# A hybrid layer on eight cores: weight loads moved to ScalarE's queue, gate rows by broadcast loads, no 128x128 mask, and the first tile's corner step at the beginning of its step

**Profiler page.** How to read it: one execution, slowest core, us unless ns; L and a number is a source line. 1 busy time by engine, 2 the same in 40 slices (tenths; PEclk the granted TensorE clock), 3 DMA queues, 4 the chain that set the end, 5 groups by cost and what they waited for, 6 DMA issues and landing times. The chain is left out here.

```text
span 1036.7 us, 15343 instructions; the slowest of 8 cores (1025.0 to 1036.7 us)
## 1 busy us (share of the span) xinstructions
PE 902.8 (87%) x5434; PEld 774.8 (75%) x5434; DVE 639.2 (62%) x1251; ACT 481.7 (46%) x1037; POOL 273.5 (26%) x572
## 2 busy tenths in 40 slices
PE   5997959989999999999945657799879899999986
PEld 4786748778878888888932535688868899998875
DVE  4783668577876796778536673444437855555473
ACT  4474635555565555654146352332335644444331
POOL 4800464255544554575301230000000000000001
PEclk9998979999999999979956667999999999999999
DMA  7346122531232222322017303000009566666601
GB/s 210 113 118 180 53 56 75 166 98 55 77 116 86 75 75 50 104 61 78 6 30 196 94 1 143 1 1 1 1 3 332 184 185 182 197 210 188 198 21 41
DMA packets 53947, 105.11 MB, mean 101 GB/s; under 512 B 22508, under 2 KB 23788, under 8 KB 53488
## 3 DMA queue, kind: packets, MB, share of 16 engines
q1 hardware_dynamic: 53872, 104.13, 33.3%
HBM read 94.28 MB, written 9.83 MB: 100 GB/s over the span
## 5 line engine op out<-in xcount | busy, mean ns | idle before, releaser
L569 PE MATMUL pre_h<-pre_x_hi,pre_w_lo 128*128 128x512 f32 (+1 forms) x440 | 185.9, 423 | 19.1 <-DVE pre_w_lo L1019 10.7
L571 PE MATMUL pre_h<-pre_x_hi,pre_w_hi 128*128 128x512 f32 (+1 forms) x440 | 166.0, 377 | 0.0
L570 PE MATMUL pre_h<-pre_x_lo,pre_w_hi 128*128 128x512 f32 (+1 forms) x440 | 165.3, 376 | 0.0
L2296 DVE TENSOR_TENSOR tail_w_lo<-early_w_raw,tail_w_hi 128x1024 fp32r<-128x1024 f32 x84 | 101.6, 1223 | 60.9 <-ACT tail_w_hi L2215 60.9
L2215 ACT ACTIVATE tail_w_hi<-early_w_raw 128x1024 fp32r<-128x1024 f32 x84 | 87.6, 1056 | 58.1 <-PE tail_low_ps L2157 29.7
L569 PEld LDWEIGHTS pre_h<-pre_x_hi,pre_w_lo 128*128 128x128 f32 x440 | 85.3, 194 | 38.0 <-DVE pre_w_lo L1019 11.5
L1019 DVE TENSOR_TENSOR pre_w_lo<-pre_w_raw,pre_w_hi 128x1024 fp32r<-128x1024 f32 x55 | 73.0, 1329 | 64.5 <-ACT pre_w_hi L795 64.5
L2155 PE MATMUL tail_low_ps<-tail_xT_hi,tail_w_lo 128*128 128x256 f32 x352 | 100.5, 285 | 1.2 <-DVE tail_xT_lo L2349 1.2
L2156 PE MATMUL tail_low_ps<-tail_xT_lo,tail_w_hi 128*128 128x256 f32 x352 | 100.3, 285 | 0.0
L2157 PE MATMUL tail_low_ps<-tail_xT_hi,tail_w_hi 128*128 128x256 f32 x352 | 100.3, 285 | 0.0
L571 PEld LDWEIGHTS pre_h<-pre_x_hi,pre_w_hi 128*128 128x128 f32 x440 | 85.0, 193 | 15.6
(11 more groups left out here) (344 smaller groups left out, 2064.0 us busy)
## 6 DMA issues: line engine op xcount, KB each, us to landing
early_w_raw<-w_tail SPq DMA_DIRECT2D x84, 512.0 KB, 4.2
pre_w_raw<-w_in SPq DMA_DIRECT2D x55, 512.0 KB, 4.4
pre_x_raw<-xT SPq DMA_DIRECT2D x32, 256.0 KB, 5.7
scratch_blocks_L<-pre_L SPq DMA_DIRECT2D x12, 256.0 KB, 2.4
scratch_hT<-pre_lat_out SPq DMA_DIRECT2D x8, 256.0 KB, 6.0
lat_kv<-scratch_hT SPq DMA_DIRECT2D x4, 512.0 KB, 7.9
tail_affine<-affine SPq DMA_DIRECT2D x2, 1024.0 KB, 9.2
lat_w_raw<-w_uq SPq DMA_DIRECT2D x3, 512.0 KB, 7.3
```

Source lines behind the costliest of these rows:

```text
L569: pe.matmul(acc, w_lo[:, slot, ws], x_hi[:, k, cols], start=(k == 0), stop=False)
L570: pe.matmul(acc, w_hi[:, slot, ws], x_lo[:, k, cols], start=False, stop=False)
L571: op = pe.matmul(acc, w_hi[:, slot, ws], x_hi[:, k, cols], start=False, stop=(k == KD - 1))
L2296: dve.tensor_tensor(w_lo[:, u % RING], w_raw[:, u % RAW], w_hi[:, u % RING].bitcast(F32), ALU.subtract).then_inc(w_lo_done, 1)
```

**Timings so far.**

- median of 3 runs: 1058.32 us (1049.69 to 1062.08)
- the profiled execution: 1038.43 us, span 1036.7 us on its slowest core
- busy, share of the span: TensorE 87%, VectorE 62%, ScalarE 46%, GpSimd 26%
- prefix: about the first 500 us
- TensorE busy in 0 to 500 us: 456.90 us
- granted clock in 75-100, 125-150, 425-450, 450-475 us: 0.86, 0.73, 0.88, 0.85
- granted clock in the other stretches of 25 us up to 500: 1.00
- VectorE's idle time before the weights' low half (whole run): 64.5 us, for ScalarE's high half
- ScalarE's idle time before the weights' high half: 20.5 us, for the weights' transfer

**Reference program.**

```python
h = x @ w_in                                   # 2048 x 1024, times 1024 x 2760
q, k, v, z, b, a, c_q, c_kv, k_r = jnp.split(h, IN_SPLITS, axis=-1)
qkv = jax.nn.silu(causal_dwconv(jnp.concatenate([q, k, v], -1), conv_w))
beta = sigmoid(b);  g = -exp(a_log) * softplus(a + dt_bias)
g = jnp.cumsum(chunks(g), axis=-1)
decay = jnp.exp(jnp.where(tri_incl, g[..., :, None] - g[..., None, :], -jnp.inf))
lower = jnp.where(tri_strict, jnp.einsum('nbhid,nbhjd->nbhij', k_beta, k) * decay, 0.0)
sol = lax.linalg.triangular_solve(lower + jnp.eye(CHUNK), rhs, left_side=True, lower=True, unit_diagonal=True)
attn = jnp.where(tri_incl, jnp.einsum('nbhid,nbhjd->nbhij', q, k) * decay, 0.0)
# then a scan over the chunks: v_new, the outputs and the state
```

**Modification.** Weights are loaded by issues on ScalarE's queue, each one point after the low half that frees its buffer, and one more load goes out at the start. The running gate sums of a block are also made as rows (one more product), copied, stored to HBM and read back by a broadcast load for each tile into a double buffer; the broadcast product with ones and its GpSimd operation are gone, and with them waits around the bank b3. L is made with the unmasked decay; the part above the diagonal is dropped inside the 16x16 blocks, by one more GpSimd operation in each inverse. The mask for the attention product remains. The first tile's transposes and corner product stand at the beginning of its step as those of the other tiles do.

```diff
@@ projection_plan
+                if u + 5 < len(units):
+                    two["act"].append(("load", u + 5, None))
@@ substitute
-            eng.tensor_tensor(inv[:, b], ident_b[:], low, ALU.subtract).then_inc(inv_step, 1)
+            eng.tensor_tensor(part[:], low, strict[:], ALU.mult).then_inc(inv_step, 1)
+            eng.wait_ge(inv_step, n + 1)
+            eng.tensor_tensor(inv[:, b], ident_b[:], part[:], ALU.subtract).then_inc(inv_step, 1)
...
-        def masks(eng, m):
+        def mask(eng, m):
             eng.wait_ge(dec_done, m + 1)
-            reached(eng, L_done, m)
-            eng.tensor_tensor(dec[:, 0], dif[:, m % 2], each(below[:]), ALU.mult).then_inc(masked, 1)
-            if own(m):
-                reached(eng, attn_done, own_of(m))
-                eng.tensor_tensor(dec[:, 1], dif[:, m % 2], each(upto[:]), ALU.mult).then_inc(masked_q, 1)
+            reached(eng, attn_done, own_of(m))
+            eng.tensor_tensor(dec[:], dif[:, m % 2], each(upto[:]), ALU.mult).then_inc(masked_q, 1)
@@ sync
-                    if kind == "w" and n + 1 < ALL:
-                        load_w(n + 1)
...
+            def store_row(b):
+                sp.wait_ge(row_copied, b + 1)
+                sp.dma_start(gate_rows[b], row[:]).then_inc(row_stored, 16)
+
+            def load_cums(m):
+                b, i = divmod(m, PER_BLOCK)
+                sp.wait_ge(row_stored, 16 * (b + 1))
+                reached(sp, dif_done, m - 1)
+                reached(sp, eg_done, m - 1)
+                reached(sp, qeg_done, own_of(m - 1))
+                src = gate_rows[b][HEADS * i:HEADS * (i + 1)].rearrange("h p -> (h p)").partition_broadcast(P)
+                sp.dma_start(cums[:, m % 2].rearrange("p h f -> p (h f)"), src).then_inc(cums_loaded[m % 2], 16)
...
             load_w(3)
+            load_w(4)
...
+                if r < TILES - 1:
+                    if (r + 1) % PER_BLOCK == 0:
+                        store_row((r + 1) // PER_BLOCK)
+                    load_cums(r + 1)
                 if m is not None and m <= LATE:
                     store_L(m)
                     load_blocks(m)
@@ gpsimd
-            def sums(m):
...
-                pool.tensor_tensor(cums[:], each(upto[:]), heads(of(m, GATE)), ALU.mult).then_inc(cums_done, 1)
...
-                    if m <= LATE:
-                        masks(pool, m)
@@ tensor
+                    pe.matmul(flat(b1)[0:w, P:2 * P], src, upto[:], start=True, stop=True)
                     pe.matmul(flat(b1)[:, 0:w], upto[:], src, start=True, stop=True)
...
                 for h in range(HEADS):
-                    pe.transpose(b2[:, h], value(m, h), ident[:])
-                reached(pe, L_done, m)
-                reached(pe, attn_done, own_of(m))
-                pe.wait_ge(cums_done, m + 1)
-                pe.matmul(flat(b3), ones[:], cums[:].rearrange("p h f -> p (h f)"), start=True, stop=True).then_inc(turned_done, 1)
+                    op = pe.transpose(b2[:, h], value(m, h), ident[:])
+                op.then_inc(turned_done, 1)
...
                 else:
-                    pe.wait_ge(eg_done, m + 1)
-                    pe.wait_ge(dif_done, m + 1)
+                    reached(pe, L_done, m)
@@ scalar
+            def load_w(n):
+                act.wait_ge(w_lo_done, n - W_RAW + 1)
+                act.dma_start(w_raw[:, n % W_RAW], a["w_in"][units[n][1]]).then_inc(w_loaded[n % W_RAW], 16)
...
+                    reached(act, row_stored, 16 * add)
+                    act.activation(row[:], flat(b1)[0:w, P:2 * P], ACT.Copy).then_inc(row_copied, 1)
...
             def p_decays(m):
-                act.wait_ge(turned_done, m + 1)
+                g = cums[:, m % 2]
+                act.wait_ge(cums_loaded[m % 2], 16 * (m // 2 + 1))
                 reached(act, s_done, m - 3)
...
-                reached(act, masked, m - 1)
+                reached(act, L_done, m - 1)
@@ vector
             def p_lower(m):
                 dve.wait_ge(gram_k_done, m + 1)
-                dve.wait_ge(masked, m + 1)
+                dve.wait_ge(dec_done, m + 1)
...
-                if solve and n > 0:
+                if solve:
                     s_t(n, 0)
                     s_z(n, 0)
                 along(r, 0)
...
-                if n == 0:
-                    s_t(n, 0)
-                    s_z(n, 0)
...
-                if late:
-                    masks(dve, m)
+                if late and own(m):
+                    mask(dve, m)
```

More of the change, by code:

```diff
@@ L148, in projection_plan, with prefix @@
     return units, plan
-def prefix(nc, a, hT, tables, blocks_L, blocks_U, mix):
+def prefix(nc, a, hT, tables, gate_rows, blocks_L, blocks_U, mix):
     BASE = 16
@@ L196, in prefix @@
         scal = s.sb("scal", [P, TILES, 5 * HEADS])
-        ident, ones, upto, below, diag = (s.sb(n, [P, P]) for n in ("ident", "ones", "upto", "below", "diag"))
+        ident, ones, upto, diag = (s.sb(n, [P, P]) for n in ("ident", "ones", "upto", "diag"))
         corner = s.sb("corner", [P, NL, P])
@@ L201, in prefix @@
         half_pi, freq = s.sb("half_pi", [P, 1]), s.sb("freq", [P, 1])
-        cums = s.sb("cums", [P, HEADS, P])
+        row = s.sb("row", [PER_BLOCK * HEADS, P])
+        cums = s.sb("cums", [P, 2, HEADS, P])
         eg_last = s.sb("eg_last", [P, 4, HEADS])
@@ L211, in prefix @@
         dif = s.sb("dif", [P, 2, HEADS, P])
-        dec = s.sb("dec", [P, 2, HEADS, P])
+        dec = s.sb("dec", [P, HEADS, P])
         L = s.sb("L", [P, 2, HEADS, P])
         blk, inv = s.sb("blk", [HEADS * NB, 2, BASE, BASE]), s.sb("inv", [HEADS * NB, 2, BASE, BASE])
-        part = s.sb("part", [HEADS * NB, BASE * BASE // 4])
+        part = s.sb("part", [HEADS * NB, BASE, BASE])
+        strict = s.sb("strict", [HEADS * NB, BASE, BASE])
         u_blk = s.sb("u_blk", [P, 2, HEADS, BASE])
@@ L249, in prefix @@
         rate_done, pre = s.sem("rate_done"), s.sem("pre")
-        cums_done = s.sem("cums_done")
+        row_copied, row_stored = s.sem("row_copied"), s.sem("row_stored")
+        cums_loaded = [s.sem(f"cums_loaded{n}") for n in range(2)]
         k_turned, q_turned, turned_done = s.sem("k_turned"), s.sem("q_turned"), s.sem("turned_done")
@@ L255, in prefix @@
         vb_done, kdec_done, qd_done = (s.sem(n) for n in ("vb_done", "kdec_done", "qd_done"))
-        masked, masked_q = s.sem("masked"), s.sem("masked_q")
+        masked_q = s.sem("masked_q")
         gram_k_done, gram_q_done = s.sem("gram_k_done"), s.sem("gram_q_done")
@@ L271, in prefix @@
         solve_ps = [solve0, solve1]
-        N_MASKS = 1 + 2 + 2 * NL + 2 + 1
-        N_CONSTS = 8
-        INV = 1 + 2 * (BASE - 2)
+        N_MASKS = 1 + 1 + 2 * NL + 2 + 2
+        N_CONSTS = 9
+        INV = 2 + 2 * (BASE - 2)
         LAST_STEP = TILES + 3
@@ L355, in substitute @@
                 row = inv[:, b, 0:k, k:k + 1].broadcast_to(shape)
-                to = part[:, 0:shape[1] * shape[2]].rearrange("p (j i) -> p j i", j=k)
+                to = part[:].rearrange("p j i -> p (j i)")[:, 0:shape[1] * shape[2]].rearrange("p (j i) -> p j i", j=k)
                 rest = inv[:, b, 0:k, k + 1:]
-                eng.wait_ge(inv_step, n + 2 * k - 1)
+                eng.wait_ge(inv_step, n + 2 * k)
                 eng.tensor_tensor(to, by, row, ALU.mult).then_inc(inv_step, 1)
-                eng.wait_ge(inv_step, n + 2 * k)
+                eng.wait_ge(inv_step, n + 2 * k + 1)
                 eng.tensor_tensor(rest, rest, to, ALU.subtract).then_inc(inv_step, 1)
-        def masks(eng, m):
+        def mask(eng, m):
             eng.wait_ge(dec_done, m + 1)
-            reached(eng, L_done, m)
-            eng.tensor_tensor(dec[:, 0], dif[:, m % 2], each(below[:]), ALU.mult).then_inc(masked, 1)
-            if own(m):
-                reached(eng, attn_done, own_of(m))
-                eng.tensor_tensor(dec[:, 1], dif[:, m % 2], each(upto[:]), ALU.mult).then_inc(masked_q, 1)
+            reached(eng, attn_done, own_of(m))
+            eng.tensor_tensor(dec[:], dif[:, m % 2], each(upto[:]), ALU.mult).then_inc(masked_q, 1)
         @block.sync
@@ L492, in _ @@
             pool.memset(ident_b[:], 0.0).then_inc(const_sem, 1)
+            pool.memset(strict[:], 1.0).then_inc(const_sem, 1)
             pool.memset(half_pi[:], float(np.pi / 2)).then_inc(const_sem, 1)
@@ L496, in _ @@
             put(upto[:], ones[:], ALU.is_ge, 0.0, 0, [[1, P]], -1)
-            put(below[:], ones[:], ALU.is_gt, 0.0, 0, [[-1, P]], 1)
             for l, size in enumerate(LEVELS):
@@ L506, in _ @@
             put(ident_b[:], ident_b[:], ALU.not_equal, 1.0, 0, [[1, BASE], [-1, BASE]], 0)
+            put(strict[:], strict[:], ALU.is_gt, 0.0, 0, [[-1, BASE], [1, BASE]], 0)
             assert n_put[0] == N_MASKS
@@ L529, in _ @@
                 do().then_inc(angle, 1)
-            def sums(m):
-                reached(pool, turned_done, m)
-                pool.wait_ge(pre, PRE * (m // PER_BLOCK + 1))
```

(29 more changed lines are left out.)

**Estimate beforehand.** Between 150 and 425 us TensorE was taken to bound the kernel, with VectorE next. Terms of -14.5 us (matmul), -5.5 us (first tile's waits) and +3 us (new short waits) gave -17 us, so 1041 us, range 1027 to 1054.

**Effect.** The edit cost 1.3% of the run time.

| | before | changed |
|---|---|---|
| median | 1054.01 us (4 runs, 1046.88 to 1062.08) | 1062.99 us (4 runs, 1059.32 to 1082.2) |
| ratio | | 1.0129, 95% interval 1.0071 to 1.0186 |
| span of the profiled execution, slowest core | 1036.7 us | 1057.6 us |
| first key transposes, mean of the 8 cores | 87.3 us | 95.2 us |
| key transposes of the last tile, mean of 8 | 472.5 us | 491.8 us |

All of the loss lies in the prefix: +19.6 us at its end. The first tile's transposes come 7.9 us later, and from them to the last tile's it is 11.4 us more (385.2 us before, 396.6 after). One run of the four is left out of the ratio, since two of its cores had a lower granted clock. The two profiled executions lie further apart than the medians, since that of the kernel before took 1038.43 us and its median is 1054.01.

What follows compares the result with a forecast made beforehand.

Steps and rivals of the forecast that it cites:

- TensorE bounds the steps; matmul time taken away shortens them: Between 150 and 425 us: sixteen broadcasts (16.4 us) go, 2 us of new products come back, about -14.5 us of matmul time.
- the 2 that were forecast: TensorE: one 128-column product per block of four tiles, some 0.5 us each, 2 us in all given back.
- VectorE was named as the next limit: Between 150 and 425 us: VectorE, 20.67 of 25 us busy, limits through its in-order queue once TensorE's matmul time falls.
- One more GpSimd operation: part of 3 us of short waits.: One more operation in each inverse (a similar subtraction took 0.85 us), within about 3 us of new short waits in all.
- Waits around the first tile's corner: -5.5 us.: Between 118 and 150 us: the key product's 1.93 us wait goes, most of the corner's 6.59 too; net about -5.5 us.
- Its wait for the first inverse, forecast at 6 or 7 us: First tile: TensorE, its order unchanged, comes earlier to the inverse and may wait 6 or 7 us, against 4.85 before.
- Earlier weights help little.: Loading weights earlier gains little, since TensorE's weight waits lie at the start; no size given.
- The way to a slower kernel: ScalarE, blocked at weight issues, delays copies and decays 2 us in some 16 steps: 1070 us; slower by over 1%, 0.06.
- The clock: TensorE at full granted clock between 150 and 425 us; the clock of 0.73 between 118 and 150 us left as is.

**Why the prediction was wrong.**

The prediction was 1041 us, a gain of 17. The kernel became 1.3% slower (interval 0.7 to 1.9%).

**The main cause** is the order of the sync queue, for which the prediction's sum had no term: it put the gate rows' stores and broadcast loads at nothing. L, the lower-triangular matrix of a tile, goes out to HBM, comes back as blocks, is inverted on GpSimd and goes out and back again, and the sync queue waits inside that loop, in order. The change put a broadcast load of 256 KB for each tile ahead of L's store, and at each block border also the store of the gate rows, with a wait for its landing (8.6 us for the three borders inside the loop). L then lay finished for 3.8 us on average before it was stored (0.6 before), and its store took 4.0 us to the next issue (2.8 before). At the borders it lay 11.3, 6.5 and 3.2 us (4.2, 0 and 0 before, means of the 8 cores), and of the 19.6 us that the prefix lost, 17.4 were lost one or two steps behind them. TensorE's wait for the inverse rose from 6.4 to 19.2 us, mean of the cores. With nothing altered but the order, L first and the rows later, the prefix ended 18.2 us sooner (534.4 against 552.6) and the kernel took 1.0025 of the time before, interval 1.0005 to 1.0045.

**"TensorE bounds the steps; matmul time taken away shortens them" (-14.5 us).** This step failed as well. The terms were right: 16.4 us of broadcasts went, and the new product takes 1.6 us in all, near the 2 that were forecast. But the steps were bound twice. TensorE was 24.53 of 25 us busy, and the way of a tile from L to the spread of its inverse took 27.4 us in a step of 27.8, with some 3 us of slack. The slack is VectorE's: the inverse's load was issued 4.9 us ahead of the copy that needs it, which can follow after 1.9. Shares of busy time showed the first and hid the second: GpSimd was 14.41 of 25 us busy. Even with the better order a step fell only from 27.8 to 27.6 us, and with one GpSimd operation less in each inverse the prefix ended 4.6 us sooner. VectorE was named as the next limit; its own new idle time was waiting for the inverse's transfer (2.6 us before, 40.3 after).

**"One more GpSimd operation: part of 3 us of short waits."** Mis-sized. The operation takes 0.92 us, 14.7 us in 16 inverses. Without it the prefix ends 7.0 us sooner in the changed kernel, and 4.6 us sooner with the better order, where the kernel reached 0.9915 of the time before (1.0025 with the operation). So a third to a half of it counts by the ends of the prefix; with the better order the ratios give some 11 us, three quarters of it. The 128x128 mask that it replaced was waited for in two tiles only on the slowest core (4.8 and 1.9 us).

**"Waits around the first tile's corner: -5.5 us."** Right in kind. The 1.93 us of the key product and VectorE's 4.79 us are gone, and the 6.59 us that TensorE waited for the corner product's mask fell to 1.65. Its wait for the first inverse, forecast at 6 or 7 us, was 4.81. From the first tile's transposes to the third's it is 35.7 us instead of 39.7 on the slowest core, 4.0 less, of which some 2 belong to the broadcasts of two tiles. So the term was -5.5 where at most 4 was got.

**What the prediction left out: the start.** The queue waited 10.7 us for the first row's store, 8 KB issued right behind two stores of 256 KB, and the second block's x loads stood behind it: TensorE waited 13.0 us for x, 6.1 before. But L of tile 1 was done 2.0 us earlier than in the kernel before (mean of the 8 cores), so this late start was made good. Moving the first broadcast load behind the x loads brought the wait to 6.8 us and the end of the prefix forward by only 2.7 us (1.0178 of the kernel before): the first tile's decays then waited 6.14 us for the broadcast load instead.

**"Earlier weights help little."** Wrong. Put back on the sync queue they made the prefix 10.8 us longer in the changed kernel, and 17.3 us longer with the better order. The prediction looked at TensorE's waits for the weights, which lie at the start; what grew in the steps is VectorE's wait for the high half (75.8 us with the weights back, 56.9 without), and from L's store to the issue of the block loads, which a weight load then stands ahead of (4.3 against 3.0 us). What each of the two is worth was not taken apart. The Trainium skill ("DMA: Bandwidth & Descriptors", Issuing engines are not separate DMA queues) has a second issuing engine save only the time to start a transfer, usually a small one. In this kernel it saved more, and the measurement decides: the first queue stands at its waits for much of the time (220.1 us at the inverse alone), and what is issued behind them is late.

**The way to a slower kernel** that the prediction named, ScalarE blocked at the weight issues, did not come about as the balance: the kernel with those issues taken off ScalarE was the slower one.

**The clock** went the wrong way too. After the 6.17 us wait at 223 to 229 us eight short products took 1.97 us, where the kernel before took 1.10 us for them in the same place after a wait of 1.12. At 225 to 250 us the granted clock was 0.86, a stretch that lies partly at the lower of the two levels (1.2 GHz). Over 100 to 500 us it was 0.94, against 0.97. What the lower clock cost by itself was not measured.

What stays open: with the better order and the weights on ScalarE's queue, 14.8 us less matmul time gave no gain (1.0025), and of what is missing 4.6 us, or 11 by the ratios, are the GpSimd operation's. That kernel was 4.2 us ahead of the one before at tile 7 and 0.1 at tile 8; what it lost there was not tried. Whether the rows' store or the broadcast loads did the harm in the changed kernel was not tried apart either. The first transposes still come 4.0 us later than before (91.3 against 87.3); that some of it is ScalarE's issues follows from 89.9 with the weights put back, the rest was not taken apart. How much the two queues' transfers cost each other was not measured either.

**What to carry to other kernels.**

Before time is taken from the busiest engine, follow one tile around its slowest loop, through the transfers and the queue that issues them, and compare that length with the step: an engine that is 98% busy can have a second bound 3 us behind it. Then look at the borders, the steps with extra transfers, by themselves: here they held nine tenths of the loss. A new transfer in an in-order queue costs more than its bytes: it has the waits ahead of it, and it holds up what stands behind it; put short round trips that a loop depends on first, and anything that must wait for its own landing last. An operation moved from where nobody waits for it into that loop costs time in every step that the loop sets: here 4.6 to 7.0 us for 14.7 us of operations.

**What the runs showed of the hardware.**

- The 8 KB store of the first gate rows held the queue for 10.7 us behind its issue, with two stores of 256 KB issued up to 1.4 us ahead of it and a weight load of 512 KB issued by ScalarE 0.5 us after; the four such stores took 3.7 us to land in the median. So a short transfer's time depended on what was in flight beside it.
- A 32 KB store went from the usual 1.5 us to 5.5 with a 512 KB load from the other queue issued 0.7 us before it. The Trainium skill ("DMA: Bandwidth & Descriptors", Anatomy of one DMA — SWDGE (gpsimd) path) puts most of the fixed time of about 2 us of a transfer that GpSimd issues on the receipt of the write. No run here takes that time apart, and none of these transfers is GpSimd's; the shortest times from such a store to the load that waited for it, on the sync queue, were 1.5 us for 32 KB and 2.0 us for the 256 KB of L.
- A GpSimd product of 32 partitions x 256 elements took 0.85 us in the median (0.92 in the mean), where the 128 x 512 product for the gate sums in the kernel before took 1.03 us in the median: an eighth of the elements, half as many in each partition, 0.8 of the time.
